# Attention products in high and low parts: scores, values and the heads' sums of squares

### Which function is being tuned?

```python
def diff_attend(q1, q2, k1, k2, v, qc, kc, lam):
    mask = kc[None, :] <= qc[:, None]
    s1 = jnp.einsum('bhqd,bhkd->bhqk', q1, k1) * scale      # 128 deep
    s2 = jnp.einsum('bhqd,bhkd->bhqk', q2, k2) * scale
    p1 = jax.nn.softmax(jnp.where(mask, s1, neg), axis=-1)
    p2 = jax.nn.softmax(jnp.where(mask, s2, neg), axis=-1)
    a = p1 - lam * p2
    return jnp.einsum('bhqk,bhkd->bhqd', a, v)              # v has 256 channels
...
proj = h @ w_in
q, k, v, g = jnp.split(proj, 4, axis=-1)
...                                                         # rope on 32 channels of q and k
outs = [diff_attend(first 16 rows), diff_attend(rows 16 to 144, keys 0 to 144),
        diff_attend(rows 144 to 272, keys 0 to 272)]
o = rms_norm(concatenate(outs), subln_g) * (1.0 - lam_init) # over a head's 256 channels
return (o * jax.nn.silu(g)) @ w_out
```

### What was edited?

Queries, keys, the transposed probabilities, the transposed values and the sum of the squares each get a high part in the reduced type and a low part, and the plain products on them become several products in the reduced type.

- Scores and values: three matmuls for each one before (high by high, high by low, low by high).
- The sum of squares: in turns 2 to 7, two matmuls in the reduced type (low part, then high part) with ones in the reduced type for one plain matmul. In turns 8 and 9 the two plain matmuls stay, in the other order.
- ScalarE makes the high parts of queries and keys (`qk_hi`, two copies of 544 columns) after the high parts of the turn's last slot, the high part of the sum of squares (`osq_r`), and all high parts of `at` and `vn`, whose first two blocks VectorE copied before. `at` is now packed: 272, 192 and 64 columns without the parts that are never read.
- VectorE makes the low parts: two subtractions of 544 columns for queries and keys and one of 272 for the sum, between the addition of the squares and the gate; and five for `vn` and `at` in the place of the copy of `vn`.
- Waits: scores now wait for the low parts of queries and keys (`qk_steps`), and with values for the low parts of `at` (`at_lo_ready`); the sum of squares waits for the low part of the sum (`osq_steps`, four counts a turn); VectorE waits for ScalarE's copies (`at_hi_ready`) before its five subtractions.
- GpSimd copies the ones into the reduced type and no longer clears `at`.
- Memory: `qk_hi` and `rot` lie in the last two tiles of the output's parts (`xb`), and `ro` in the place of `so`.

```diff
--- before.py
+++ after.py
@@ -726,6 +726,8 @@
 QUERIES = [(0, 16), (16, 144), (144, 272)]
 SCORES_AT = [0, 16, 160]
 SEEN_BY = [(0, 272), (80, 272), (208, 272)]
+AT_OF = [slice(0, 272), slice(272, 464), slice(464, 528)]
+AT_FROM = [(6, slice(0, 272)), (7, slice(64, 256)), (6, slice(336, 400))]
 SCALE = 128 ** -0.5
 HALF_ROWS = ROWS // 2
 
@@ -757,8 +759,9 @@
     def scores(v):
         for comp in range(2):
             for q, (a, b) in enumerate(QUERIES):
-                m = pe.matmul(ps[:, 4 + comp, SCORES_AT[q]:SCORES_AT[q] + b], t["qk"][:, comp, a:a + P],
-                              t["qk"][:, 2 + comp, 0:b], start=True, stop=True)
+                for of_q, of_k in (("qk_hi", "qk_hi"), ("qk_hi", "qk_lo"), ("qk_lo", "qk_hi")):
+                    m = pe.matmul(ps[:, 4 + comp, SCORES_AT[q]:SCORES_AT[q] + b], t[of_q][0][:, comp, a:a + P],
+                                  t[of_k][1][:, comp, 0:b], start=of_q == of_k, stop=of_q == "qk_lo")
         m.then_inc(S("scores_done"), 1)
 
     def out_slot(slot, s, half, js, **how):
@@ -773,8 +776,9 @@
     def values():
         for j in range(2):
             for kb, (a, b) in enumerate(SEEN_BY):
-                m = pe.matmul(ps[:, 6 + j, a:b], t["vn"][:, kb, j * P:j * P + P], t["at"][:, kb, a:b],
-                              start=kb == 0, stop=kb == 2)
+                for of_v, of_a in (("vn", "at"), ("vn", "at_lo"), ("vn_lo", "at")):
+                    m = pe.matmul(ps[:, 6 + j, a:b], t[of_v][:, kb, j * P:j * P + P], t[of_a][:, AT_OF[kb]],
+                                  start=kb == 0 and (of_v, of_a) == ("vn", "at"), stop=kb == 2 and of_v == "vn_lo")
         m.then_inc(S("values_done"), 1)
 
     def begin_sums():
@@ -813,17 +817,15 @@
         if h == HEADS:
             out_slot(0, 0, 0, G_FIRST, before=free)
         if cur:
-            w("qk_ready", h)
+            pe.wait_ge(S("qk_steps"), at(3 * h, i, 3))
             if h == 1:
                 pe.wait_ge(S("values_out_taken"), 1)
             if old:
-                w("at_ready", h - 1)
-                w("vn_ready", h - 1)
+                w("at_lo_ready", h - 1)
             scores(h)
         if old:
             if not cur:
-                w("at_ready", h - 1)
-                w("vn_ready", h - 1)
+                w("at_lo_ready", h - 1)
             values()
         if proj:
             if h == 1:
@@ -843,10 +845,13 @@
         if old:
             if cur:
                 w("probs_ready", h)
-            pe.wait_ge(S("osq_ready"), at(2 * (h - 1), i, 2) if proj else HEADS - 2 + h - 1)
-            tiles = 1 if proj else 2
-            for j in range(tiles):
-                m = pe.matmul(ps[:, 5 if cur else 7, 0:ROWS], c.const("ones"), t["osq"][:, j, :], start=j == 0, stop=j == tiles - 1)
+            if proj:
+                pe.wait_ge(S("osq_steps"), at(4 * (h - 1), i, 4))
+            else:
+                pe.wait_ge(S("osq_steps"), 3 * (HEADS - 2) + h - 1)
+            ones, osq = (t["ones_r"][:], t["osq_r"]) if proj else (c.const("ones"), t["osq"])
+            for j in (1, 0):
+                m = pe.matmul(ps[:, 5 if cur else 7, 0:ROWS], ones, osq[:, j, :], start=j == 1, stop=j == 0)
             m.then_inc(S("osum_done"), 1)
         if h == HEADS:
             out_slot(2, 2, 0, (0, 1), halves=(1,), used=False)
@@ -880,6 +885,7 @@
 
     head(0, None, True, False, False)
     head(1, None, True, True, False)
+    pe.wait_ge(S("zeros"), 1)
     with pe.Fori(0, HEADS - 2) as i:
         head(2, i, True, True, True)
     head(HEADS, None, False, True, True)
@@ -927,13 +933,19 @@
             if not cur:
                 sp(6)
             sp(7)
+            act.wait_ge(S("qk_steps"), at(3 * h + 1, i, 3))
+            act.copy(t["qk_hi"][0], t["qk"][:, 0:2, :])
+            act.copy(t["qk_hi"][1], t["qk"][:, 2:4, :]).then_inc(S("qk_steps"), 1)
         if old:
             w("o_ready", h - 1)
-            act.activation(t["osq"][:], t["o"][:], ACT.Square).then_inc(S("osq_ready"), 1)
+            act.activation(t["osq"][:], t["o"][:], ACT.Square).then_inc(S("osq_steps"), 1)
             if h > HEADS:
                 split_hi(c, act, FIRST_SLOT["attn_out"] + 4)
         if proj:
             sp(8)
+            if old:
+                act.wait_ge(S("osq_steps"), at(4 * (h - 1) - 2, i, 4))
+                act.copy(t["osq_r"][:, 1, :], t["osq"][:, 0, :]).then_inc(S("osq_steps"), 1)
         if old:
             w("osum_done", h - 1)
             act.activation(t["so"][:], ps[:, 5 if cur else 7, 0:ROWS], ACT.Sqrt, bias=c.eps["eps"],
@@ -941,10 +953,10 @@
         if cur:
             sp(9 if proj else 3)
             w("turned", h)
-            act.copy(t["at"][:, 0, :], ps[:, 6, 0:272])
-            act.copy(t["at"][:, 1, 16:272], ps[:, 7, 0:256])
+            for kb in range(3):
+                act.copy(t["at"][:, AT_OF[kb]], ps[:, AT_FROM[kb][0], AT_FROM[kb][1]])
             act.copy(t["vn"][:, 2, :], ps[:, 7, 256:512])
-            act.copy(t["at"][:, 2, 144:272], ps[:, 6, 272:400]).then_inc(S("at_ready"), 1)
+            act.copy(t["vn"][:, 0:2, :], ps[:, 4, :].rearrange("p (b n) -> p b n", b=2)).then_inc(S("at_hi_ready"), 1)
         if proj:
             if not cur:
                 sp(9)
@@ -967,7 +979,8 @@
     S = c.sem
     pool.memset(t["p"][:], 0.0)
     pool.memset(t["a"][:], 0.0)
-    pool.memset(t["at"][:], 0.0)
+    pool.wait_ge(S("consts_in"), 32)
+    pool.tensor_copy(t["ones_r"][:], c.const("ones"))
     pool.memset(t["vt"][:], 0.0)
     pool.memset(t["st"][:, 12:18], 1.0)
     pool.memset(t["st"][:, 0:12], 0.0).then_inc(S("zeros"), 1)
@@ -1034,8 +1047,8 @@
         if proj:
             st.did(rotate(0))
             sp(6)
-            rotate(2).then_inc(S("qk_ready"), 1)
-            w("qk_ready", h + 1)
+            rotate(2).then_inc(S("qk_steps"), 1)
+            dve.wait_ge(S("qk_steps"), at(3 * h + 1, i, 3))
             sp(7)
         if old:
             w("values_done", h - 1)
@@ -1060,8 +1073,15 @@
         if proj:
             sp(8)
             if old:
-                dve.wait_ge(S("osq_ready"), at(2 * (h - 1) - 1, i, 2))
-                dve.tensor_tensor(t["osq"][:, 0, :], t["osq"][:, 0, :], t["osq"][:, 1, :], ALU.add).then_inc(S("osq_ready"), 1)
+                dve.wait_ge(S("osq_steps"), at(4 * (h - 1) - 3, i, 4))
+                dve.tensor_tensor(t["osq"][:, 0, :], t["osq"][:, 0, :], t["osq"][:, 1, :], ALU.add).then_inc(S("osq_steps"), 1)
+            dve.wait_ge(S("qk_steps"), at(3 * h + 2, i, 3))
+            dve.tensor_tensor(t["qk_lo"][0], t["qk"][:, 0:2, :], t["qk_hi"][0].bitcast(F32), ALU.subtract)
+            dve.tensor_tensor(t["qk_lo"][1], t["qk"][:, 2:4, :], t["qk_hi"][1].bitcast(F32), ALU.subtract).then_inc(S("qk_steps"), 1)
+            if old:
+                dve.wait_ge(S("osq_steps"), at(4 * (h - 1) - 1, i, 4))
+                dve.tensor_tensor(t["osq_r"][:, 0, :], t["osq"][:, 0, :], t["osq_r"][:, 1, :].bitcast(F32),
+                                  ALU.subtract).then_inc(S("osq_steps"), 1)
             dve.wait_ge(S("slot_used"), at(n + 8, i, 8))
             if h == 0:
                 dve.wait_ge(S("zeros"), 1)
@@ -1076,7 +1096,13 @@
                               ALU.mult).then_inc(S("values_out_taken"), 1)
             sp(9)
         if cur:
-            dve.tensor_copy(t["vn"][:, 0:2, :], ps[:, 4, :].rearrange("p (b n) -> p b n", b=2)).then_inc(S("vn_ready"), 1)
+            w("at_hi_ready", h)
+            low = lambda to, of, hi: dve.tensor_tensor(to, of, hi.bitcast(F32), ALU.subtract)
+            low(t["vn_lo"][:, 0:2, :], ps[:, 4, :].rearrange("p (b n) -> p b n", b=2), t["vn"][:, 0:2, :])
+            low(t["vn_lo"][:, 2, :], ps[:, 7, 256:512], t["vn"][:, 2, :])
+            for kb in range(3):
+                m = low(t["at_lo"][:, AT_OF[kb]], ps[:, AT_FROM[kb][0], AT_FROM[kb][1]], t["at"][:, AT_OF[kb]])
+            m.then_inc(S("at_lo_ready"), 1)
         if old:
             w("oroot_done", h - 1)
             st.did(dve.reciprocal(t["ro"][:], t["so"][:]))
@@ -2824,14 +2850,22 @@
         consts = c.sb(ctx, "consts_first", [P, columns(CONSTS_FIRST)[1]])
         rope = {f"{x}2": consts[:, a:a + SEQ] for x in ("cos", "sin") for a in [columns(CONSTS_FIRST)[0][f"rope_{x}"][0]]}
         with ExitStack() as first:
+            with ExitStack() as scope:
+                rot = place(scope, [("in_front_of_rot", [P, KT - 2, ROWS]), ("rot", [P, 2, ROWS])])["rot"]
             c.xb = [c.sb(first, f"xb_{x}", [P, KT, ROWS], F32R) for x in ("hi", "lo")]
             with ExitStack() as scope:
-                t["attn"] = place(scope, [
-                    ("qk", [P, 4, ROWS]), ("rot", [P, 2, ROWS]), ("p", [P, 2, 3, ROWS]), ("a", [P, 3 * 3 * P]),
-                    ("at", [P, 3, ROWS]), ("vt", [P, 2, 3 * P]), ("vn", [P, 3, HEAD_V]), ("o", [P, 2, ROWS]),
-                    ("osq", [P, 2, ROWS]), ("rs", [P, ROWS]), ("ro", [P, ROWS]), ("so", [P, ROWS]), ("st", [P, 24]),
```

(14 more changed lines are left out.)

### What did one profiled run look like?

The page is one execution under the profiler, slowest core; times in us unless marked ns, Lnnn a source line. Parts: engine busy times, 40 slices in busy tenths (PEclk is TensorE's granted clock), DMA queues, the critical chain, the costliest instruction groups (busy, mean ns, idle before and its releaser), DMA issues.

```text
span 2439.5 us, 50836 instructions
## 1 busy us (share of the span) xinstructions
PE 2414.7 (99%) x21762; PEld 2365.8 (97%) x21762; DVE 1610.4 (66%) x1912; ACT 1200.4 (49%) x1688; POOL 114.0 (5%) x68
## 2 busy tenths in 40 slices
PE   8999999999999999999999999999999999999999
PEld 8999999999999999999999999999999999999987
DVE  6666667748556498586576545587666666666684
ACT  5444455545344484464455334554444444443564
POOL 0000000003600002002100000000000000000000
PEclk9999999999999999999999999999999999999999
DMA  6444444354555564352444555455555555555543
GB/s 240 159 162 162 155 142 162 137 179 165 184 190 181 182 235 157 106 190 89 158 154 156 219 183 188 173 195 189 181 183 187 189 189 184 182 185 188 207 173 138
DMA packets 59092, 425.57 MB, mean 174 GB/s; under 512 B 6576, under 2 KB 6704, under 8 KB 8400
## 3 DMA queue, kind: packets, MB, share of 16 engines
q1 hardware_dynamic: 58464, 421.68, 48.1%
q0 software_dynamic: 496, 1.90, 0.2%
HBM read 419.23 MB, written 4.33 MB: 174 GB/s over the span
## 4 chain that ended last, share of the span: by engine, by line
PE 94%; DVE 3%; ACT 1%; DMA 1%; issue 0%; DVEq 0%; SPq 0%; ACTq 0%
PE banks L244 27%; PE banks L246 27%; PE banks L245 26%; PE banks L298 2%; PE banks L2376 1%; PE banks L2378 1%; PE banks L300 1%; PE banks L2377 1%; PE banks L299 1%; DVE weights_lo_sb L207 1%; DMA raw_weights_sb<-weights 1%; PE banks L573 1%; PE banks L760 1%; PE banks L776 0%; PE banks L1470 0%
## 5 line engine op out<-in xcount | busy, mean ns | idle before, releaser
L244 PE MATMUL banks<-xa_hi_sb,weights_hi_sb 128*128 128x256 f32 (+3 forms) x4290 | 1218.9, 284 | 11.2 <-DVE xa_lo_sb L337 9.9
L246 PE MATMUL banks<-xa_hi_sb,weights_lo_sb 128*128 128x256 f32 (+3 forms) x4290 | 1209.2, 282 | 0.0
L245 PE MATMUL banks<-xa_lo_sb,weights_hi_sb 128*128 128x256 f32 (+3 forms) x4290 | 1207.3, 281 | 0.0
L207 DVE TENSOR_TENSOR weights_lo_sb<-raw_weights_sb,weights_hi_sb 128x1024 fp32r<-128x1024 f32 x786 | 934.4, 1233 | 261.7 <-ACT weights_hi_sb L186 256.1
L186 ACT CAST weights_hi_sb<-raw_weights_sb 128x1024 fp32r<-128x1024 f32 x786 | 779.9, 1047 | 558.4 <-DMA raw_weights_sb<-weights 557.9
L244 PEld LDWEIGHTS banks<-xa_hi_sb,weights_hi_sb 128*128 128x128 f32 x4290 | 806.5, 188 | 15.2 <-issue 12.4
L245 PEld LDWEIGHTS banks<-xa_lo_sb,weights_hi_sb 128*128 128x128 f32 x4290 | 809.2, 189 | 0.2
L246 PEld LDWEIGHTS banks<-xa_hi_sb,weights_lo_sb 128*128 128x128 f32 x4290 | 807.5, 188 | 0.0
L244 PE MATMUL banks<-xb_hi_sb,weights_hi_sb 128*128 128x256 f32 (+1 forms) x688 | 196.6, 286 | 0.6 <-DVE o_sb L1042 0.3
L246 PE MATMUL banks<-xb_hi_sb,weights_lo_sb 128*128 128x256 f32 (+1 forms) x688 | 195.0, 283 | 0.0
L245 PE MATMUL banks<-xb_lo_sb,weights_hi_sb 128*128 128x256 f32 (+1 forms) x688 | 194.8, 283 | 0.0
(11 more groups left out here) (462 smaller groups left out, 2272.8 us busy)
## 6 DMA issues: line engine op xcount, KB each, us to landing
raw_weights_sb<-weights SPq DMA_DIRECT2D x393, 1024.0 KB, 4.8
h_sb<-h SPq DMA_DIRECT2D x4, 544.0 KB, 8.3
h_aside<-h_sb SPq DMA_DIRECT2D x1, 2176.0 KB, 9.1
h_sb<-h_aside SPq DMA_DIRECT2D x1, 2176.0 KB, 9.7
out<-y_sb SPq DMA_DIRECT2D x4, 512.0 KB, 2.7
conv_gate_sb<-ple_gain POOLq DMA_DIRECT2D x1, 512.0 KB, 5.0
conv_value_sb<-ple_gain POOLq DMA_DIRECT2D x1, 512.0 KB, 7.9
masks_sb<-consts_rw POOLq DMA_DIRECT2D x1, 448.0 KB, 5.6
```

Of the source, the lines that this page charges most:

```text
L207: dve.tensor_tensor(c.w_lo[n % RAW][:, half], c.raw[n % RAW][:, half], c.w_hi[n % RAW][:, half].bitcast(F32), ALU.subtract).then_inc(c.sem ...
L244: pe.matmul(out, w_hi[:, k, a], x_hi[:, tile, cols], start=begin, stop=False)
L245: pe.matmul(out, w_hi[:, k, a], x_lo[:, tile, cols], start=False, stop=False)
L246: done = pe.matmul(out, w_lo[:, k, a], x_hi[:, tile, cols], start=False, stop=end)
```

### How long did it take before?

| | |
|---|---|
| median of three runs | 2441.29 us (2440.8 to 2442.96) |
| the profiled execution's own time | 2441.39 us |
| its span, first to last instruction | 2439.5 us |
| TensorE busy | 2414.7 us, 99% |
| VectorE busy | 1610.4 us, 66% |
| ScalarE busy | 1200.4 us, 49% |
| mean granted clock of TensorE | 0.999 |
| the attention's turns 2 to 7 | 54 us each, about 113 to 437 us |

### What did the forecast say?

TensorE, busy 99% of the span, was taken to bound the kernel. Six loop heads at 0.47 (2.8), head 1 0.23 and last heads 2.8 made +5.9 us on 2441.29: 2447.3 us, range 2443 to 2460.

### What happened to the run time?

Change in run time: +0.32%.

The changed kernel took 2449.06 us (median of nine runs, 2447.52 to 2452.29), the kernel before, run beside it, 2441.3: a ratio of 1.0032, 95% interval [1.0024, 1.0041]. That is slower, as forecast, and 1.8 us above the 2447.3 of the prediction. The profiled execution took 2449.42 us, 1.6 more than its span of 2447.8.

What follows compares the result with a forecast made beforehand.

Steps and rivals of the forecast that it cites:

- The price of a narrow product: Scores and values: each narrow split product costs one weight load, 0.111 us; scores +0.23, values +0.12 us a head.
- Rival (d): Scores and values: narrow split products pay columns at the plain price; +18 us, 2459.3 us; chance 0.15.
- (b): Scores and values: loads hide, columns alone pay, but the sum of squares waits; -0.4 us, 2441.0 us; chance 0.11.
- (c): Scores and values: loads hide as in (b), and VectorE is in time; -6.1 us, 2435.3 us; chance 0.06.
- The late sum of squares: Loop heads: TensorE waits 0.33 us for the sum's low part, made after VectorE's low parts of queries and keys.
- Rival (a): Loop heads: sum of squares not late, VectorE's subtractions shorter or started sooner; +3.9 us, 2445.3 us; chance 0.18.
- head 1: First head: has scores only and no old head on VectorE; +0.23 us.
- VectorE's longer work at the values: Loop heads: five low parts replace one copy, +1.1 us on VectorE; costed at nothing, 0 to 0.2 us kept per head.
- the term of the last heads: Last two heads: +1.1 us ahead of the sum of squares, +1.7 before the last values; together +2.8 us.
- the forecast's own range: Whole kernel: 2445.5 to 2449.5 us, for a wait of 0.2 or 0.5 and a weight half costing 0.2.

Runs made afterwards that it cites:

- e5: Changed kernel with the 16-column block in each half of the scores computed 80 columns wide; 2450.84 us in one execution.
- e2: Changed kernel with the low part of the sum of squares made between the two low parts of queries and keys; 2447.16 us, ratio 1.0026.
- e6: Kernel before with only the sum of squares split, into two reduced-type products; 2439.68 us, ratio 0.9990.
- e1: Changed kernel with the sum of squares back to one plain product in turns 2 to 7; 2448.04 us, ratio 1.0030.
- e10: Kernel before, all products plain, with three more VectorE copies ahead of its copy for the last head's values; 2444.0 us, ratio 1.0011.
- e3: Changed kernel with the last head's values plain and their copies side by side on ScalarE and VectorE; 2446.31 us, ratio 1.0020.
- e4: Changed kernel with four unread plain products on TensorE ahead of its wait for the last values; 2449.38 us, ratio 1.0032.
- e9: Changed kernel with the changes of e2 and e3 together; 2444.78 us, ratio 1.0009.
- e8: Changed kernel with values from high parts alone, the twelve products with low parts left out; 2447.31 us in one execution.
- e7: Changed kernel with only the 272-column blocks of scores and values split, narrower ones plain, sum ordered as in e2; 2439.15 us, ratio 0.9988.

### Why was the prediction right, and where it was short?

**The price of a narrow product** is a load, as taken from the earlier trace rows: scores took 2.11 us (forecast 2.08), and did not answer to 64 columns more (e5). Rival (d) fell with that, and (b) and (c) with the 0.11 us between narrow products. The Trainium skill (TensorE: Matmul & The Clock Gate, LDWEIGHTS) has a load take its columns over 1.2 GHz, by estimate 107 ns for 128; the 0.10 to 0.11 us between e5's rows agree. Values were over-priced: they grew by 0.08 us, not by 0.12.

**The late sum of squares**: forecast 0.33 us, measured 0.31 (e2 against the changed kernel). By starts, about 0.23 of it stands ahead of the first product, and 0.11 between the two, which start 0.23 apart behind the wait and 0.12 without it (e2). Rival (a) is out. The split saves less than the 0.21 forecast, 0.16 a turn in e6 and 0.17 between e1 and e2: the sum does fall from 0.46 to 0.25, but the four slots behind it take 24.26 us instead of 24.21 without a gap among them, and why is open. A turn grew by 0.46 (forecast 0.47) and head 1 by 0.20 (0.23). That the turn fits to 0.01 is in part luck, since the misses at values and split sum cancel. VectorE's longer work at the values cost nothing in the loop: in turns 2 to 6 of the changed kernel no product, those at the sum aside, starts more than 0.21 us behind the one before it.

**The last heads**: from scores to their sum 13.29 to 14.38 us, +1.1 as forecast. The list of TensorE's waits in the changed kernel names both places:

```profile
PE banks L780 <- DVE at_lo_sb L1100: 2.0, 1, 2.0
PE banks L854 <- ACT osq_sb L941: 1.0, 1, 1.0
```

From transposes to last values 3.25 became 4.92, +1.7 as forecast.

**What was short** is the term of the last heads: "+1.7. The reciprocal behind it and all that follows shift along." What follows did not only shift. From the last values to the last sum the profiled execution took 9.81 us instead of 7.18, because the clock was at half from 469.0 to 475.8 us, behind the wait of 2.0 us. The chain shows it, products 0.23 us apart where the earlier trace rows give 0.125:

```profile
468.08 3.36 PE banks L780 x18
471.44 0.39 PE banks L244
471.82 0.23 PE banks L245
472.05 0.23 PE banks L246
```

The term of +2.8 thus measured 5.4 in that execution. The wait was forecast; that TensorE would be slower behind it was not weighed. That the fall comes with the wait is shown from both sides, with one profile each: e10 puts the wait into the kernel before and gets the fall, e3, e4 and e9 take it away or fill it and do not. Over all profiles, of six with a wait of 1.9 to 2.1 us there (after, e1, e2, e5, e8, e10) five show the fall; of six with less (before, e3, e4, e6, e7, e9; at most 0.6) none. So the wait makes the fall likely, not certain; what decides it in a single execution the traces do not show. The Trainium skill (TensorE: Matmul & The Clock Gate, HAM oscillation) tells of a kernel in which the array falls to the low clock behind waits of about 3 to 5 us; the runs here show such a fall, behind a shorter wait of 2.0 us.

In the nine runs the time goes with the mean granted clock: the three with a mean of 0.999 or 1.000 took 2447.52, 2447.73 and 2447.78 us, within 0.5 of the forecast; the six at 0.997 and 0.998 took 2449.05 to 2452.29. One of the six is the profiled one; where the clock fell in the other five is not known. It need not be this place: the kernel before has no such wait, and its profile no such fall, yet of its executions beside the experiments 14 took 2442.9 to 2445.1 us where most took 2440.2 to 2441.8, and all but one of the 14 have a mean of 0.998 or 0.999. So the 2.6 us behind the wait are shown for the profiled execution, and only likely for the median. That the median still lies within the forecast's own range, up to 2449.5, is owed to room that was left for other terms.

**What stays open**: why the clock also falls, in eight of the ten experiments' profiles, at the wait for the low part of a small product at about 899 us. TensorE waits 1.8 us there in the profiles of before, after, e3 and e10, with no fall, and 2.1 to 2.7 in e1, e2, e4, e5, e8 and e9, with one; but e6 and e7 show a fall behind 1.8. From the last sum to TensorE's last product, e2 and e4 took 2.5 to 2.7 us longer than the changed kernel, e6 and e7, with a fall there too, no longer (1965.2 and 1965.4 us). No experiment was made on it.

### What carries over to other kernels?

What splitting a 32-bit product in three is worth depends on its columns, since each of the three brings a weight load: against two plain instructions it won at 272 columns (0.375 against 0.46 us) and lost with blocks down to 16 mixed in (scores 2.11 against 1.85), so choose by block, not by operation (e7). Have what a product is about to wait for made ahead of low parts that are needed only a turn later; one subtraction in the wrong place cost 0.31 us in each of six heads. And where engines hand over without cover, at the ends of a loop, a wait of TensorE like the one here can cost more than its length: look at the clock column behind it, and keep the old form there if it is shorter.

### What did the runs show of the hardware that was not expected?

A single wait of 1.9 to 2.1 us in the last heads, a stage with TensorE busy for 33.02 of 36 us, was followed by half clock for 3.4 us (e1, e8, e10) or 6.8 us (after, e5), once in six profiles by none (e2). Plain values took 3.87 instead of 2.20 us there (e10). Four plain products ahead of the wait's end held the clock at 1.00 in the one profile taken (e4). The eleven runs of e10, one program, fall into two groups 1.2 us apart, which the traces do not explain. And a block that grew from 16 to 80 columns cost nothing on TensorE (e5).
